# The down projection of a gated MLP as seven products of quarter blocks, with block sums made on VectorE and two tensors kept in DRAM

### What is the reference?

```python
    h = rmsnorm(x, norm2_w[i]) * (1.0 + sc2) + sh2
    gate, up = jnp.split(causal_dwconv(h @ w_up[i], conv_ff_w[i]), 2, axis=-1)
    x = x + gt2 * ((jax.nn.silu(gate) * up) @ w_down[i])
return rmsnorm(x, norm_f_w)
```

### Which lines change?

The down projection, a product of 1024 x 2816 by 2816 x 1024, becomes seven products of quarter size (512 x 1408 by 1408 x 512), numbered 1, 2, 6, 5, 7, 3, 4 in the order in which they run; each has 11 blocks of 128 rows, in five groups of two and one of one. Four of the right factors are sums and differences of quarters of `w_down`: VectorE makes them during the up projection, and they go to DRAM. Three of the left factors are sums of activations, which VectorE makes between the remainders. The results are collected in four buffers; products 6, 7 and 3 are added in PSUM to what stands there. `x2` is stored to DRAM after the mixer and read back late. In products 1, 2 and 4 GpSimd makes the remainders of the right factor (in product 1 those of the left one too), in all others VectorE makes both.

```diff
-        RING = 6
-        SPLIT_AT = [64, 16, 0, 144, 32, 48]
-        RAW_W_AT = [136, 192, 196, 76, 112, 116]
-        RAW_A_AT = [140, 142, 28, 30, 120, 122]
...
+        DG = 6
+        G_SIZE = (2, 2, 2, 2, 2, 1)
+        DSLOTS = 4
...
+        t_raw = [sb(f"t_raw{n}", base + o * KIB, [2, D]) for n, o in enumerate((80, 88))]
+        t_out = sb("t_out", base + 96 * KIB, [4, BANK])
...
+        x2_dram = nc.dram_tensor("x2_dram", [P, TT, D], F32).ap()
+        t_dram = nc.dram_tensor("t_dram", [FT // 2, P, 4, BANK], F32).ap()
...
+        DOWN_ORDER = (1, 2, 6, 5, 7, 3, 4)
+        GROUPS = DG * len(DOWN_ORDER)
...
+        T_OF = {5: 0, 6: 1, 7: 2, 4: 3}
+        SLOT_FREED = (1, 5, 7, 2)
+        POOL_WEIGHTS = (2, 4)
...
+        def bank_of(n, tile):
+
+            return (3 if op_of(n) in (1, 6, 7, 4) else 7) - tile
...
+            def load_sums(m):
+
+                if m >= 2:
+                    sp.wait_ge(s.t_sum, 4 * (m - 1))
+                for row, f in enumerate((m, KP + m)):
+                    sp.dma_start(t_raw[m % 2][:, row, :], wdown_v[:, f, :]).then_inc(s.t_in[m % 2], 16)
+
+            def store_sums(m):
+
+                sp.wait_ge(s.t_sum, 4 * (m + 1))
+                sp.dma_start(t_dram[m], t_out[:, :, :]).then_inc(s.t_saved, 16)
...
+            def load_first_down(g):
+
+                sp.dma_start(r1[g][:, :, :], act_block(0, g, 0)).then_inc(s.b_in[g % 4], 16)
+                load_b(g)
...
             load_up(0)
             load_up(1)
+            sp.wait_ge(s.x2_out, 4 * TT)
+            for half in range(2):
+                sp.dma_start(x2_dram[:, half * TH:(half + 1) * TH, :], x2[:, half * TH:(half + 1) * TH, :]
+                             ).then_inc(s.x2_saved, 16)
+            sp.wait_ge(s.x2_saved, 32)
+            sp.wait_ge(s.norm_xn, N2 + TT)
+            load_sums(0)
             for f in range(2, FT):
                 load_up(f)
                 store_act(f - 2)
-            load_down(0)
+                if f % 2:
+                    load_sums(f // 2)
+                    store_sums(f // 2 - 1)
+            sp.wait_ge(s.up_lo, 7 * FT)
+            for g in range(2):
+                load_first_down(g)
             store_act(FT - 2)
-            for n in range(1, RING):
-                load_down(n)
+            store_sums(KP - 1)
+            for g in range(2, 4):
+                load_first_down(g)
             store_act(FT - 1)
-            sp.wait_ge(s.prod_mm, product_done(FT - 1, 7))
+            sp.wait_ge(s.t_saved, 16 * KP)
+            for g in range(4, DG):
+                load_first_down(g)
+            sp.wait_ge(s.act_out, 16 * FT)
+            sp.wait_ge(s.prod_mm, product_done(FT - 1, 4))
+            for g in range(DG):
+                load_b(group(2, g))
+                load_a(2, g)
+                if g % 2:
+                    load_a(6, g // 2)
...
-            def down_lo(n):
-
-                slot = n % RING
-                pool.wait_ge(s.down_hi, 2 * n + 1)
-                pool.tensor_tensor(wd_split[slot][:, 1, :], wd_raw[slot][:, :], wd_split[slot][:, 0, :].bitcast(F32),
-                                   ALU.subtract).then_inc(s.down_lo, 1)
-                if n < SPLIT_HERE:
-                    pool.wait_ge(s.down_hi, 2 * n + 2)
-                    pool.tensor_tensor(ad_split[slot][:, 1, :], ad_raw[slot][:, :],
-                                       ad_split[slot][:, 0, :].bitcast(F32), ALU.subtract).then_inc(s.down_lo, 1)
+            def weight_lo(n):
+
+                slot, size = n % DSLOTS, G_SIZE[n % DG]
+                pool.wait_ge(s.down_hi, 2 * n + 2)
+                pool.tensor_tensor(db_split[slot][:, 1, 0:size, :], b_full(n),
+                                   db_split[slot][:, 0, 0:size, :].bitcast(F32),
+                                   ALU.subtract).then_inc(s.down_lo_first, 1)
+
+            def first_lo(n):
+
+                slot, size = n % DSLOTS, G_SIZE[n % DG]
+                for part, (full, split) in enumerate(((a_full(n), da_split), (b_full(n), db_split))):
+                    pool.wait_ge(s.down_hi, 2 * n + part + 1)
+                    pool.tensor_tensor(split[slot][:, 1, 0:size, :], full, split[slot][:, 0, 0:size, :].bitcast(F32),
+                                       ALU.subtract).then_inc(s.down_lo_first, 1)
...
-            for n in range(STEPS):
-                down_lo(n)
+            for n in range(DG):
+                first_lo(n)
+            for n in range(DG, GROUPS):
+                if op_of(n) in POOL_WEIGHTS:
+                    weight_lo(n)
...
             def down_top(n):
 
-                slot = n % RING
-                wait(s.down_in[slot], 32 * (n // RING + 1))
-                if n < RING:
+                slot, op, g, size = n % DSLOTS, op_of(n), n % DG, G_SIZE[n % DG]
+                if n < DSLOTS:
                     wait(s.prod_mm, product_done(FT - 1, SLOT_FREED[n]))
                 else:
-                    wait(s.down_mm, n - RING + 1)
-                act.activation(wd_split[slot][:, 0, :], wd_raw[slot][:, :], ACT.Copy).then_inc(s.down_hi, 1)
-                act.activation(ad_split[slot][:, 0, :], ad_raw[slot][:, :], ACT.Copy).then_inc(s.down_hi, 1)
+                    wait(s.down_mm, n - DSLOTS + 1)
+                if op in (2, 4):
+                    wait(s.a_in[a_slot(op, g)], a_arrived(op, g))
+                elif op == 6:
+                    wait(s.down_sum, down_summed(6, g, 1))
+                elif op in (7, 3):
+                    wait(s.down_sum, down_summed(op, g))
+                wait(s.b_in[n % 4], b_arrived(n))
+                act.activation(da_split[slot][:, 0, 0:size, :], a_full(n), ACT.Copy).then_inc(s.down_hi, 1)
+                act.activation(db_split[slot][:, 0, 0:size, :], b_full(n), ACT.Copy).then_inc(s.down_hi, 1)
+
+            def keep(op, q):
+                wait(s.down_mm, group(op, DG - 1) + 1)
+                for pair in range(2):
+                    act.activation(quarter(q, pair).rearrange("p a n -> p (a n)"), banks_of(op, pair),
+                                   ACT.Copy).then_inc(s.q_kept, 1)
...
+            def sum_down(m, which):
+
+                raw, out = t_raw[m % 2], t_out
+                b11, b12, b21, b22 = (raw[:, row, half * BANK:(half + 1) * BANK] for row in range(2) for half in range(2))
+                if which == 0:
+                    dve.wait_ge(s.t_in[m % 2], T_BASE + 32 * (m // 2 + 1))
+                    if m:
+                        dve.wait_ge(s.t_saved, 16 * m)
+                    dve.tensor_tensor(out[:, 0, :], b12, b11, ALU.subtract).then_inc(s.t_sum, 1)
+                    dve.tensor_tensor(out[:, 2, :], b22, b12, ALU.subtract).then_inc(s.t_sum, 1)
+                else:
+                    dve.wait_ge(s.t_sum, 4 * m + 1)
+                    dve.tensor_tensor(out[:, 1, :], b22, out[:, 0, :], ALU.subtract).then_inc(s.t_sum, 1)
+                    dve.wait_ge(s.t_sum, 4 * m + 3)
+                    dve.tensor_tensor(out[:, 3, :], out[:, 1, :], b21, ALU.subtract).then_inc(s.t_sum, 1)
...
                 take_c22(f)
                 if more:
                     sum_w(f + 1, 7)
+                if f:
+                    sum_down((f - 1) // 2, (f - 1) % 2)
+                if not more:
+                    sum_down(f // 2, 1)
                 take_c12(f)
...
-            def down_act_lo(n):
-
-                slot = n % RING
-                dve.wait_ge(s.down_hi, 2 * n + 2)
-                dve.tensor_tensor(ad_split[slot][:, 1, :], ad_raw[slot][:, :], ad_split[slot][:, 0, :].bitcast(F32),
-                                  ALU.subtract).then_inc(s.down_act_lo, 1)
...
+            def down_lo(n):
+
+                slot, size = n % DSLOTS, G_SIZE[n % DG]
+                for part, (full, split) in enumerate(((a_full(n), da_split), (b_full(n), db_split))):
+                    if part and op_of(n) in POOL_WEIGHTS:
+                        break
+                    dve.wait_ge(s.down_hi, 2 * n + part + 1)
+                    dve.tensor_tensor(split[slot][:, 1, 0:size, :], full, split[slot][:, 0, 0:size, :].bitcast(F32),
+                                      ALU.subtract).then_inc(s.down_lo, 1)
+
+            def sums(op, g):
+
+                raw = a_raw[a_slot(op, g)][:, 0:G_SIZE[g], :]
+                dve.wait_ge(s.a_in[a_slot(op, g)], a_arrived(op, g))
+                if op == 6:
+                    dve.tensor_tensor(r3[g][:, :, :], r3[g][:, :, :], raw, ALU.add).then_inc(s.down_sum, 1)
+                    dve.wait_ge(s.down_lo_first, 2 * g + 1)
+                    dve.wait_ge(s.down_sum, down_summed(6, g))
+                    dve.tensor_tensor(r1[g][:, :, :], r3[g][:, :, :], r1[g][:, :, :], ALU.subtract).then_inc(s.down_sum, 1)
...
+            def add(op, q):
+
+                dve.wait_ge(s.down_mm, group(op, DG - 1) + 1)
+                for pair in range(2):
+                    piece = quarter(q, pair)
```

(288 more changed lines are left out.)

90 lines of the change are left out of this document (44 added, 46 removed).

### What does the profiler show before the change?

The page is one execution under the profiler, slowest core; times in us unless marked ns, Lnnn a source line. Parts: engine busy times, 40 slices in busy tenths (PEclk is TensorE's granted clock), DMA queues, the critical chain, the costliest instruction groups (busy, mean ns, idle before and its releaser), DMA issues.

```text
span 1296.7 us, 16508 instructions
## 1 busy us (share of the span) xinstructions
PE 1240.0 (96%) x6010; PEld 1031.7 (80%) x6010; DVE 721.2 (56%) x881; ACT 589.8 (45%) x848; POOL 700.8 (54%) x465
## 2 busy tenths in 40 slices
PE   5899999999996999999799999999999999999997
PEld 5678888888885898787688888888888878888886
DVE  3645345244487463637965556656555546458445
ACT  5343636246545566526644444434444443215221
POOL 2039758668942646103866555555655666427430
PEclk8899999999999999999999999999999999999999
DMA  9614332424622413010231332332233176426501
GB/s 315 192 42 121 102 94 69 126 71 133 171 49 42 163 26 128 1 33 1 65 95 53 98 98 64 83 98 80 68 98 98 51 257 261 146 98 215 192 1 65
DMA packets 161345, 134.84 MB, mean 104 GB/s; under 512 B 15280, under 2 KB 141565, under 8 KB 161277
## 3 DMA queue, kind: packets, MB, share of 16 engines
q1 hardware_dynamic: 160912, 133.79, 34.5%
q10 hardware_dynamic: 364, 0.14, 0.0%
HBM read 115.52 MB, written 18.39 MB: 103 GB/s over the span
## 4 chain that ended last, share of the span: by engine, by line
PE 64%; POOL 13%; issue 7%; DVE 5%; DMA 2%; ACT 2%; SPq 0%; POOLq 0%; ACTq 0%; DVEq 0%
PE ps L2586 19%; PE ps L2587 19%; PE ps L2588 19%; POOL ada_raw L1006 4%; POOL ada_raw L1009 3%; PE ps L2846 3%; POOL w_split L989 3%; POOL ada_raw L1011 2%; DVE inv_lanes L2072 1%; DVE sub_tmp L2068 1%; POOL ada_sum L1015 1%; DMA h_room<-in_w_out_dram 1%; PE ps L3032 1%; PE ps L2981 1%; DMA kk_lanes<-kk_dram 0%
## 5 line engine op out<-in xcount | busy, mean ns | idle before, releaser
L2586 PE MATMUL ps<-h_p,w_units 128*128 128x512 f32 x616 | 241.0, 391 | 5.8 <-POOL w_units L1166 4.1
L2587 PE MATMUL ps<-h_p,w_units 128*128 128x512 f32 x616 | 240.2, 390 | 0.0
L2588 PE MATMUL ps<-h_p,w_units 128*128 128x512 f32 x616 | 240.2, 390 | 0.0
L2586 PE MATMUL ps<-h,w_split 128*128 128x512 f32 x448 | 178.1, 398 | 2.5 <-DVE h L1928 2.5
L2587 PE MATMUL ps<-h,w_split 128*128 128x512 f32 x448 | 176.2, 393 | 0.0
L2588 PE MATMUL ps<-h,w_split 128*128 128x512 f32 x448 | 176.0, 393 | 0.0
L1166 POOL TENSOR_TENSOR w_units<-f_units,w_units 128x512 fp32r<-128x512 f32 x88 | 113.8, 1304 | 113.1 <-ACT w_units L1716 48.4
L1191 POOL TENSOR_TENSOR wd_split<-wd_raw,wd_split 128x1024 fp32r<-128x1024 f32 x44 | 110.1, 2509 | 108.9 <-ACT wd_split L1818 108.8
L2537 DVE TENSOR_TENSOR ad_split<-ad_raw,ad_split 128x512 fp32r<-128x512 f32 x40 | 98.9, 2486 | 78.0 <-ACT ad_split L1819 78.0
L2586 PEld LDWEIGHTS ps<-h_p,w_units 128*128 128x128 f32 x616 | 116.0, 188 | 31.6 <-issue 6.5
L2586 PE MATMUL ps<-wd_split,ad_split 128*128 128x512 f32 x352 | 137.1, 390 | 1.4 <-DVE ps L2490 1.1
(11 more groups left out here) (368 smaller groups left out, 2312.0 us busy)
## 6 DMA issues: line engine op xcount, KB each, us to landing
w_up_raw<-in_w_up_dram SPq DMA_DIRECT2D x44, 512.0 KB, 5.3
wd_raw<-in_w_down_dram SPq DMA_DIRECT2D x44, 512.0 KB, 4.1
ada_raw<-in_ada_w_dram SPq DMA_DIRECT2D x32, 512.0 KB, 3.9
w_raw<-in_w_in_dram SPq DMA_DIRECT2D x28, 512.0 KB, 5.6
act_dram<-cg SPq DMA_DIRECT2D x22, 512.0 KB, 3.3
ad_raw<-act_dram SPq DMA_DIRECT2D x44, 256.0 KB, 4.4
ada_pairs<-in_ada_w_dram SPq DMA_DIRECT2D x6, 1024.0 KB, 11.9
h_room<-in_w_out_dram SPq DMA_DIRECT2D x8, 512.0 KB, 6.6
```

Of the source, the lines that this page charges most:

```text
L2586: pe.matmul(dst, a_hi, b_hi, start=(first and n == 0), stop=False, skip_group_check=onto)
L2587: pe.matmul(dst, a_hi, b_lo, start=False, stop=False, skip_group_check=onto)
L2588: mm = pe.matmul(dst, a_lo, b_hi, start=False, stop=(last and n == len(pairs) - 1), skip_group_check=onto)
```

### How fast was the old version?

| | us |
|---|---|
| time, median of 3 runs (range) | 1301.43 (1300.45 to 1301.46) |
| span of the profiled execution | 1296.7 |
| TensorE busy | 1240.0 (96%) |
| VectorE busy | 721.2 (56%) |
| GpSimd busy | 700.8 (54%) |
| ScalarE busy | 589.8 (45%) |

### Faster or slower?

New time over old: 0.9894, so faster.

The changed kernel takes 1287.47 us, the median of four runs (1282.24 to 1289.16), against 1300.94 us before: a ratio of 0.9894, 95% interval 0.9873 to 0.9915, so 1.1% faster. The trace is of the fastest of the four, and part of its lead lies ahead of the change: the first matmul of the up projection starts there at 614.7 us, in the trace of before at 617.6. From that matmul to the end of the span are 679.1 us before and 665.8 after: 13.3 us less, which is what the medians say too.

The account below looks back on a forecast made before the run. The prediction took TensorE to bound the kernel where the change acts: 1301.4 - 29.9 (matmuls) + 10 (seam) + 3 (late loads) + 2 (closing drains) = 1286.5 us. It forecast 1287 us, range 1276 to 1300.

Parts of the forecast that it names:

- 132 matmuls fewer: Down projection: 1056 matmuls become 924; the 132 removed, at 0.227 us each, save 29.9 us, all on the path.
- new idle time where the down projection begins: At the seam: TensorE needs VectorE's take near 1051 us, but it moves to about 1061; 10 us of new idle time.
- late loads in the products: In the seven products of the down projection: an allowance of 3 us for loads that come late.
- last matmul to the end: Kernel's end: closing drains, 9 matmuls apart instead of 24, pile up for some 2 us.
- VectorE's speed: Down projection remainders: if 2.49 us is VectorE's own speed, about 99 us more, ending near 1385 us; chance of slower 0.11.
- the chain that was predicted: Seam: late sums delay third and fourth group loads; ScalarE splits them before its copy and tap; VectorE's take moves to 1061.
- the loads behind them: Seam: the third and fourth groups are loaded only after VectorE's last sums end near 1048 us, taking 5 us.
- VectorE's take of the last bank: Seam: the take at 1049.6 us, for which TensorE waits 1.06 us before the change, moves to about 1061 us.

### Why was the prediction right?

The prediction was 1287 us, faster by removing 132 matmuls, with about half of that given back. Measured were 1287.47 us. Its sum came out term by term like this, in the stage that holds the change (from the first matmul of the up projection to the end), read from the traces of before and after:

| term | predicted us | measured us |
|---|---|---|
| 132 matmuls fewer | -29.9 | -30.0 (they were put back alone) |
| new idle time where the down projection begins | +10 | +12.6 (1.4 before, 14.0 after) |
| lower clock behind it | not foreseen | +1.5 |
| late loads in the products | +3 | 0.8, within the 12.6 above |
| last matmul to the end | +2 | +2.1 (8.2 before, 10.3 after) |
| sum | -14.9 | -13.8; the stage is 13.3 shorter |

From its first matmul to that of the down projection the up projection takes 429.5 us before and after, so what VectorE adds during it cost TensorE nothing up to there.

**What made the kernel faster** is the count of matmuls. TensorE is the bound through the whole down projection; it starts a matmul every 0.227 us before and after. With 132 matmuls put back into one product, and nothing else changed, the stage grew by 29.9 to 30.1 us and the kernel was slower than before the change (1316.98 us, ratio 1.0141). The traces compared differ at the seam, where the down projection takes over (13.1 us idle against 14.0 and 13.6, and a longer stretch at the lower clock); by an estimate from their rows this moves the figure by less than half a us. None of the gain was hidden behind remainders or transfers: in the kernel after, TensorE has no idle time from 1100 to 1270 us (bounds, length, busy us with instructions, clock, transfers):

```profile
1100.00:1270.00 170.00, 170.00 (x751) 140.58 (x749) 132.37 (x120) 71.35 (x86) 22.02 (x9) 1.00 0.63 217
```

**VectorE's speed.** The prediction took the 2.49 us of a 128x512 remainder as waiting behind GpSimd and not as VectorE's own speed, which would have cost 99 us. That holds: 1.22 us for 128x1024 with GpSimd quiet, 2.07 beside it. The 0.82 us from which the prediction read VectorE's own speed was not free of GpSimd either: each of those eleven subtractions starts in the last 0.3 us of a GpSimd product, and a sum of the same shape alone takes 0.68 us. This made its estimate a little too high and changes nothing in the sum. In the last tile three of the four sums took 2.8 us each beside GpSimd's remainders; with GpSimd held back until they were over, they took 0.68 us each. The Trainium skill says the same on the page "SBUF — State Buffer", section "Who interferes with whom": a VectorE instruction with two SBUF inputs contends with a GpSimd instruction that reads SBUF. The trace agrees, with 0.68 against 2.88 us.

**What gave back nearly half** is the wait at the seam, 12.6 us in one piece, and it came by the chain that was predicted, but for its last link: VectorE's last sums, made slow by GpSimd, hold the loads of the third and fourth groups (of two blocks) of the first product, whose weights go into the room that the sums read from; and ScalarE, which works in order, holds its copy of the last up tile's first block behind the splits of the third, so the bank under TensorE's second tile stays taken. With the sums made one tile earlier, and ScalarE's order as it is, the kernel took 1277.85 us, 11.0 us less than the 1288.80 us of the changed kernel beside it, and 3.5 us of idle time were left of 13.6 (in that one's trace). The other links are contributors: with ScalarE's copy and taps moved ahead of the late splits 6.1 us came back, and TensorE then waited 4.0 us for the third group itself; with GpSimd held until the sums were over 6.9 us came back.

**What was mis-sized.** The prediction had the last sums end near 1048 us (1046.8 measured), but gave the loads behind them 5 us; they took from 1046.8 to 1055.9 us, 9 us, behind a store of 1 MB and beside each other. With the sums made early and a store of half that size ahead, it was still 8.9 us (1042.5 to 1051.4); what makes them long was not tried. The prediction named as TensorE's wait VectorE's take of the last bank; the long wait is for ScalarE's copy, two banks earlier in the same chain, and the last bank added 0.6 us. The 3 us for late loads were too much: the fifth group alone came late, by 0.8 us. The clock was left out. These errors, +2.6, +1.5, -3 and +0.1 us, nearly cancel, so the agreement to half a microsecond is luck; the mechanism and the first term are not.

**The end.** The last four tiles finish 2.0 us apart, but VectorE needs 3.1 us for each, so they pile up: from the last matmul to the end 10.3 us instead of 8.2. The last matmul before, and VectorE's start on each of the last three tiles and the last matmul after:

```profile
1288.14 0.39 PE L2588 MATMUL ps<-wd_split,ad_split 128*128 128x512 f32 x1
...
1266.13 0.70 DVE L2806 TENSOR_TENSOR ps<-ps,gate_row 128x512 f32<-128x512 f32 x1 [0.62 <-PE ps L2866]
1269.29 0.69 DVE L2806 TENSOR_TENSOR ps<-ps,gate_row 128x512 f32<-128x512 f32 x1
1269.78 0.39 PE L2866 MATMUL ps<-db_split,da_split 128*128 128x512 f32 x1
1272.43 0.69 DVE L2806 TENSOR_TENSOR ps<-ps,gate_row 128x512 f32<-128x512 f32 x1
```

This was read from the traces and not tried by itself.

### What carries over to other kernels?

Where one engine is full, count its instructions and take the distance between starts, not the duration shown for one (0.227 and not 0.39 us here): that gave what the removed matmuls were worth to within half a us. Then look at the place where the new work meets the old stage's end: ask which buffers the first loads need, who still holds them, and which engine works in order past that point; a few short sums on an engine that is not the bound cost 11 us there. Here it was enough to have the work that prepares the stage over one tile before the stage begins.

### What did the runs show of the hardware?

The clock did not come back at once behind the long wait. After 12.6 us of idle time the matmuls started 0.43 us apart, the lower of the two levels, for 2.7 us; after 5.3 us of idle time, with GpSimd held back, for 5.7 us; after 4.0 us, with ScalarE's order changed, for 3.1 us; after 2.0 us, with the sums made early, not at all. In the second trace of the changed kernel it was 4.0 us behind 12.8, and with one product issued twice, the seam being unchanged, 5.7 us behind 12.7. So the length of the slow stretch did not follow that of the wait. The Trainium skill says of the clock in "TensorE: Matmul & The Clock Gate", Part 1: "the default state is throttled, and activity releases the throttle." The rows agree: behind the waits of 4.0, 5.3 and 12.6 to 12.8 us the matmuls start at the lower level, and the full one comes back while they run.

Sharing with GpSimd cost both sides. While three sums of VectorE took 2.8 us instead of 0.68, GpSimd's remainders beside them took 2.84 us instead of 2.4.

Executions of the same kernel differed by up to 7 us. In the two traces of the changed kernel, 4.3 us apart in time, the idle time at the seam and the length of the stage agree to 0.4 us, and the up projection begins 4.1 us later in the slower one; what makes the earlier stages vary was not tried.
